# State-only turns: the next chunk's head and the current right hand side moved into the levels, dummy products taken out

**Trace summary.** The page is one execution under the profiler, slowest core; times in us unless marked ns, Lnnn a source line. Parts: engine busy times, 40 slices in busy tenths (PEclk is TensorE's granted clock), DMA queues, the critical chain, the costliest instruction groups (busy, mean ns, idle before and its releaser), DMA issues. The chain is left out here.

```text
span 1499.7 us, 40886 instructions; the slowest of 8 cores (1469.3 to 1499.7 us)
## 1 busy us (share of the span) xinstructions
PE 1327.4 (89%) x17969; PEld 1190.4 (79%) x17969; DVE 816.0 (54%) x1835; ACT 568.2 (38%) x1069; POOL 357.0 (24%) x315
## 2 busy tenths in 40 slices
PE   5899999999868889888898988998788779899996
PEld 5899999999866767777777777775666559799996
DVE  4566456679324565555554555554453356666742
ACT  4201111123235445455455554543424125444441
POOL 1100000067412343323322233332342320200001
PEclk9899999999987998889888889987876679899998
DMA  5622312247420000000000000011000076255640
GB/s 157 186 78 85 107 53 76 77 127 182 126 80 24 25 26 25 25 25 25 26 25 14 14 25 26 26 37 41 3 8 3 7 208 209 89 193 182 213 155 30
DMA packets 81905, 114.10 MB, mean 76 GB/s; under 512 B 13696, under 2 KB 65280, under 8 KB 81728
## 3 DMA queue, kind: packets, MB, share of 16 engines
q1 hardware_dynamic: 81728, 111.49, 24.7%
HBM read 92.86 MB, written 18.61 MB: 74 GB/s over the span
## 5 line engine op out<-in xcount | busy, mean ns | idle before, releaser
L63 PE MATMUL a_pp<-a_xh,a_wh 128*128 128x280 f32 (+1 forms) x512 | 161.6, 316 | 3.9 <-DVE a_raw L455 2.2
L65 PE MATMUL a_pp<-a_xh,a_wl 128*128 128x280 f32 (+1 forms) x512 | 159.7, 312 | 0.0
L64 PE MATMUL a_pp<-a_xl,a_wh 128*128 128x280 f32 (+1 forms) x512 | 159.6, 312 | 0.0
L991 ACT ACTIVATE b_t<-b_pB 128x512 f16<-128x512 f32 (+1 forms) x164 | 97.0, 592 | 98.1 <-PE b_pB L1706 96.8
L1974 DVE TENSOR_TENSOR c_wl<-k_masked,c_wh 128x1024 fp32r<-128x1024 f32 (+1 forms) x76 | 99.3, 1309 | 42.8 <-ACT c_wh L1931 40.8
L63 PE MATMUL a_pp<-f_xh,a_wh 128*128 128x384 f32 (+1 forms) x312 | 102.7, 329 | 20.5 <-DVE a_wl L228 20.5
L1931 ACT ACTIVATE c_wh<-k_masked 128x1024 fp32r<-128x1024 f32 (+1 forms) x76 | 85.6, 1129 | 80.6 <-PE c_pb L65 30.0
L63 PEld LDWEIGHTS a_pp<-a_xh,a_wh 128*128 128x128 f32 x512 | 97.8, 191 | 5.3 <-POOL a_wl L228 3.9
L64 PE MATMUL a_pp<-f_xl,a_wh 128*128 128x384 f32 (+1 forms) x312 | 101.6, 326 | 0.0
L65 PE MATMUL a_pp<-f_xh,a_wl 128*128 128x384 f32 (+1 forms) x312 | 101.5, 325 | 0.0
L64 PEld LDWEIGHTS a_pp<-a_xl,a_wh 128*128 128x128 f32 x512 | 97.7, 191 | 0.3 <-issue 0.3
(11 more groups left out here) (344 smaller groups left out, 3800.4 us busy)
## 6 DMA issues: line engine op xcount, KB each, us to landing
k_masked<-in_w_ffn_in SPq DMA_DIRECT2D x44, 512.0 KB, 3.8
a_wraw<-in_w_in SPq DMA_DIRECT2D x38, 512.0 KB, 5.1
f_space<-s_fm SPq DMA_DIRECT2D x14, 832.0 KB, 5.3
k_masked<-in_w_ffn_out SPq DMA_DIRECT2D x16, 704.0 KB, 4.3
s_fm<-a_out SPq DMA_DIRECT2D x52, 192.0 KB, 1.9
f_space<-in_xT SPq DMA_DIRECT2D x16, 384.0 KB, 6.8
s_fm<-a_out SPq DMA_DIRECT2D x33, 128.0 KB, 1.8
k_masked<-in_w_branch SPq DMA_DIRECT2D x8, 512.0 KB, 5.6
```

The lines of the kernel that those rows point to most:

```text
L63: pe.matmul(out, lhs[0], rhs[0], start=first, stop=False)
L64: pe.matmul(out, lhs[0], rhs[1], start=False, stop=False)
L65: return pe.matmul(out, lhs[1], rhs[0], start=False, stop=last)
L991: act.activation(t16[0:n, g, :, :, 0:w], pair(g)[0:n, :, :, 0:w], ACT.Copy).then_inc(S["tc"], 1)
```

**Timings so far.**

| what | before |
|---|---|
| median of 3 runs | 1504.31 us (1501.78 to 1506.35) |
| the profiled execution's own time | 1501.7 us |
| its span (slowest core) | 1499.7 us (cores 1469.3 to 1499.7) |
| mean granted TensorE clock, core 0 | 0.893 of full speed |
| TensorE (PE) busy | 1327.4 us, 89% |
| VectorE (DVE) busy | 816.0 us, 54% |
| ScalarE (ACT) busy | 568.2 us, 38% |
| GpSimd (POOL) busy | 357.0 us, 24% |

**Computes.**

```python
a = jax.nn.sigmoid(iclr_bias + xa @ w_iclr_up)
kk = heads(k * k_k)
kk = kk / jnp.maximum(jnp.sqrt(jnp.sum(kk * kk, axis=-1, keepdims=True)), 1e-12)
k = k * (1.0 + (a - 1.0) * k_a)
...
def step(s, inp):
    r_t, w_t, k_t, v_t, kk_t, a_t = inp
    sa = jnp.einsum('bhvk,bhk->bhv', s, -kk_t)
    s = (s * w_t[:, :, None, :]
         + sa[..., None] * (kk_t * a_t)[:, :, None, :]
         + v_t[..., None] * k_t[:, :, None, :])
    return s, jnp.einsum('bhvk,bhk->bhv', s, r_t)
```

**Patch.** The next chunk's key sums, rates, unit keys, scaled rows, keys and value transposes move into `between`, at earlier steps than before or from the tail; so do the current chunk's `from_state` and `inner`. The rates and the spread norms pass through half a bank of `pA` in two halves, in place of `pD`. The inverse norms are no longer copied out wide on VectorE: the products take them as a broadcast operand. The masked keys (heads 0 to 7) are issued ahead of the corrections. On GpSimd the next chunk's key squares come ahead of `first_level`, and `keys` and `scaled_keys` stand on either side of `carry_state`. All calls of `keep_clock` in the state-only turns are gone. Left out of the diff below: the helpers' signatures and semaphore counts, GpSimd's branch for full turns, and the split of `scaled_rows` into `betas`, `alphas` and `scaled_betas`.

```diff
@@ -843,14 +851,19 @@
+                if t < NT and calm(t):
+                    if not early:
+                        key_squares(t + 1)
+                    key_norms(t + 1)
                 if n:
                     for g in range(3):
                         low_part(t, g, n)
                 if t < NT and calm(t):
-                    key_squares(t + 1)
-                    key_norms(t + 1)
+                    keys(t + 1)
                 if q >= 0:
                     carry_state(q, u2, n2)
+                if t < NT and calm(t):
+                    scaled_keys(t + 1)
                 if t == 2:
                     for w in (0, 2):
                         pool.memset(m3[:, :, :, w], 0.0).then_inc(S["m3p"], 1)
...
@@ -1013,21 +1022,34 @@
 
             def between(t, u, q, l, g):
 
+                if (l, g) == (0, 0):
+                    head_in(t + 1)
                 if not full(t):
-                    if (l, g) == (0, 2):
+                    if (l, g) == (0, 2) and q >= 0:
+                        take(q, low, 0, "lu", "xs2")
+                    if (l, g) == (1, 0):
                         keep_keys(t, u, P)
-                    if (l, g) == (1, 0) and q >= 0:
-                        take(q, low, 0, "lu", "xs2")
-                    if (l, g) == (1, 1):
+                    if (l, g) == (1, 2):
                         keep_rows(t, u, P)
+                if (l, g) == (1, 0):
+                    rates(t + 1, range(0, 3))
                 if (l, g) == (1, 2):
-                    head_in(t + 1)
+                    rates(t + 1, range(3, RB))
+                if (l, g) == (2, 0):
+                    key_scales(t + 1, range(0, 2))
+                if (l, g) == (2, 1):
+                    head_decay(t + 1)
                 if (l, g) == (2, 2):
-                    head_decay(t + 1)
+                    key_scales(t + 1, range(2, 4))
+                if (l, g) == (3, 0):
+                    key_scales(t + 1, range(4, RB))
+                if (l, g) == (3, 1):
+                    exponential(t + 1, em, -1.0, "em")
+                if (l, g) == (3, 2):
+                    act.wait_ge(S["sn"], done(t - 1))
+                    exponential(t + 1, ep, 1.0, "ep")
                 if (l, g) == (4, 0):
-                    exponentials(t + 1)
-                if (l, g) == (4, 1):
-                    rates(t + 1)
+                    keep_values(t + 1, 1 - u, size(t + 1))
 
             def keep_values(t, u, n):
                 act.wait_ge(S["vt"], done(t))
...
@@ -1224,16 +1248,22 @@
                         masked_keys(t, u, 2)
                     if (l, g) == (1, 2) and q >= 0:
                         take(q, low, "u2", "us2")
+                if (l, g) == (0, 2):
+                    sums_kept(t + 1)
                 if (l, g) == (3, 0):
                     decays_made(t + 1)
-                if (l, g) == (2, 0):
-                    sums_kept(t + 1)
+                    unit_keys(t + 1, range(0, 1))
                 if (l, g) == (3, 1) and q >= 0:
                     take_state(q, 1 - u, P)
                 if (l, g) == (3, 2):
-                    inverse_norms(t + 1)
+                    unit_keys(t + 1, range(1, 2))
+                    scale_state(t, u)
+                if (l, g) == (4, 0):
+                    betas(t + 1, 1 - u, size(t + 1))
+                if (l, g) == (4, 1):
+                    alphas(t + 1, 1 - u, size(t + 1))
                 if (l, g) == (4, 2):
-                    scale_state(t, u)
+                    scaled_betas(t + 1, 1 - u, size(t + 1))
 
             def masked_head(t, u, h, n):
...
@@ -1418,21 +1449,26 @@
                 two = q >= 0
                 outputs = two and full(q)
                 if two and n:
+                    if ahead(t) and not full(t):
+                        pe.wait_ge(S["al"], done(t))
+                        pe.wait_ge(S["vts"], done(t))
+                        pe.wait_ge(S["ke"], done(t))
+                        masked_keys(t, u, range(8))
                     for g in range(3):
                         correction(q, g, n2)
-                    if ahead(t):
-                        keep_clock(pA[:, 1], 2)
-                    pe.wait_ge(S["s0c"], done(q))
-                    pe.wait_ge(S["kn"], done(t))
-                    from_state(pD, u2, 0, n2)
-                    inner(u2, range(0, 6) if full(t) else range(H), n2)
+                    if not calm(q):
+                        pe.wait_ge(S["s0c"], done(q))
+                        pe.wait_ge(S["kn"], both(t))
+                        from_state(pD, u2, 0, n2)
+                        inner(u2, range(0, 6), n2)
                 if n and not ahead(t):
                     values(t)
                 if n and full(t):
                     pe.wait_ge(S["ttf"], done(3 * t - 1))
                     pe.wait_ge(S["ke"], done(t))
                     turn6(lambda b: blk(pB, b, P, P, n), lambda b: ke[:, b, 0:n], n, "ket", True)
-                    inner(u2, range(6, H), n2)
+                    if not calm(q):
+                        inner(u2, range(6, H), n2)
                     pe.wait_ge(S["be"], done(t))
                     pe.wait_ge(S["vts"], done(t))
                     turn6(lambda b: blk(pC, b, P, P, n), lambda b: be[:, b, 0:n], n, "bet", True)
...
@@ -1466,19 +1502,16 @@
                     for g in range(2):
                         first_product(t, 0, g, n)
                 elif n:
-                    if ahead(t):
-                        keep_clock(pA[:, 1], 2)
                     pe.wait_ge(S["be"], done(t))
                     pe.wait_ge(S["al"], done(t))
                     pe.wait_ge(S["ttf"], done(3 * q + 1))
                     masked_rows(t, u, range(8))
                     pe.wait_ge(S["ttf"], done(3 * q + 2))
                     masked_rows(t, u, range(8, H))
-                    pe.wait_ge(S["vts"], done(t))
-                    pe.wait_ge(S["ke"], done(t))
-                    if ahead(t):
-                        keep_clock(pC[:, 1], 2)
-                    masked_keys(t, u, range(8))
+                    if not ahead(t):
+                        pe.wait_ge(S["vts"], done(t))
+                        pe.wait_ge(S["ke"], done(t))
+                        masked_keys(t, u, range(8))
                     transposed(t, 0, n)
                     transposed(t, 1, n)
                     first_product(t, 0, 0, n)
...
@@ -1516,11 +1549,9 @@
                         if g == 0 and t < NT and not calm(t):
                             rate_products(t + 1, range(RB))
                     if t < NT:
-                        if calm(t):
-                            values(t + 1)
-                        else:
+                        if not calm(t):
                             head_decays(t + 1)
-                        spread_norms(t + 1)
+                            spread_norms(t + 1, range(RB))
                     else:
                         pe.wait_ge(S["s0c"], done(t))
                         pe.wait_ge(S["ol"], done(fx(q)))
...
@@ -1538,42 +1569,53 @@
             def between(t, u, q, l, g):
 
                 u2 = 1 - u
+                if (l, g) == (0, 1):
+                    key_sums(t + 1, range(RB))
                 if not full(t):
-                    if (l, g) == (0, 0):
+                    if (l, g) == (0, 1):
                         pe.wait_ge(S["km3"], done(3 * t + 1))
                         masked_keys(t, u, range(8, H))
-                    if (l, g) == (0, 1):
-                        pe.wait_ge(S["km3"], done(3 * t + 2))
-                        turn6(lambda b: blk(pC, b), lambda b: ke[:, b], P, "ket", True)
                     if (l, g) == (0, 2) and q >= 0:
                         pass_on(q, u2)
                     if (l, g) == (1, 0):
+                        pe.wait_ge(S["km3"], done(3 * t + 2))
+                        turn6(lambda b: blk(pC, b), lambda b: ke[:, b], P, "ket", True)
+                    if (l, g) == (1, 1) and q >= 0:
+                        solve_rest(q, u2)
+                    if (l, g) == (1, 2):
                         pe.wait_ge(S["kets"], done(t))
                         turn6(lambda b: blk(pC, b), lambda b: be[:, b], P, "bet", True)
-                    if (l, g) == (1, 1) and q >= 0:
-                        solve_rest(q, u2)
+                if (l, g) == (1, 0):
+                    rate_products(t + 1, range(0, 3))
                 if (l, g) == (1, 2):
-                    key_sums(t + 1, range(RB))
+                    rate_products(t + 1, range(3, RB))
                 if (l, g) == (2, 0):
                     decay_products(t + 1, range(0, 1))
                 if (l, g) == (2, 1):
                     decay_products(t + 1, range(1, 2))
-                if (l, g) == (2, 2) and q >= 0:
-                    states(q, u2, P, range(0, 3))
+                if (l, g) == (2, 2):
+                    spread_norms(t + 1, range(0, 3))
+                    if q >= 0:
```

(95 more changed lines are left out.)

34 lines of the change are left out of this document (14 added, 20 removed).

**Estimate beforehand.** State-only turns were taken as bound by TensorE's order of work. About 6 us saved in the tail, 3.5 us back in the levels, net 3.1 us a turn; 14 x 3.1 = 43 us, so 1504.3 - 43 = 1461 us, range 1430 to 1498.

**After the run.** Change in run time: +9.8%.

The changed kernel takes 1650.95 us (median of 4 runs, 1650.4 to 1652.6) against 1505.33 us before in the same comparison: a ratio of 1.0978, with a 95% interval of 1.0955 to 1.1001. It is 9.8% slower.

A forecast was written before the change was run, and what follows sets the result against it.

The forecast's parts named there:

- The tail shrinks from 11.4 us to 5 or 6 us: Tail of a state-only turn, last level's products to next masked rows: 5 to 6 us in place of 11.4.
- Net gain of 3.1 us a turn: State-only turn: about 6 us leave the tail, 3.5 us come back in the levels, masked keys' wait half offset.
- The moved pieces: Value transposes, spread norms, products from the state, inner products: 5.55 us into the levels, roughly 2 us of them into gaps.
- The named terms: Per turn: about 6 us gone from the tail, 3.5 us come back in the levels.
- half of the wait that the moved masked keys open: Between masked rows and transposes: a wait left open, about half offset by everything else starting earlier; no size given.
- 14 x 3.1 us: 13 turns with dummies, 41.2 us apart, plus the border turn, each gain 3.1 us: 43 us off 1504.3.
- The products on zeros are 2.3 us of a wait and need no more counting: Dummies, 6 a turn at 0.377 us: 2.3 us of TensorE time, mostly inside the tail's wait, not counted again.
- The other side: Clock falls without dummies, long operations delay levels: turns give back 4 us, 0.9 more than gained; 1517 us; slower 0.12.
- an open wait that the prediction had named: Wait between masked rows and transposes, left open by the moved masked keys; about half offset by the earlier start.
- long VectorE operations that delay the levels: In the levels: long VectorE and ScalarE operations delay the short ones each level waits for; no separate size.

**Why the prediction was wrong.**

- **The main cause.** TensorE's granted clock. In twelve turns its mean was 0.70 in place of 0.88, and a turn took 51.3 us in place of 41.2. The change made the start of the levels thin. Products of two columns (1.50 us) now stand there, followed by many small products and no longer by products of 384 columns. Behind them TensorE waits 1.19 us for VectorE, and ahead of them 1.23 and 0.67 us for GpSimd. Somewhere in this stretch the clock falls, and it stays at half for 20 to 27 us. With the new order of the early levels alone put into the kernel before, which kept everything else, it took 1600.8 us in place of 1502.0, 99 us of loss. With the masked keys of four heads alone put back ahead of the two-column products, which ends the 1.19 us wait, the changed kernel's ratio to the kernel before fell from 1.098 to 1.060, 56 us.
- **The tail shrinks from 11.4 us to 5 or 6 us: nearly right.** It measured 6.3 us from the last level's products to the next masked rows, 5.1 us less.
- **Net gain of 3.1 us a turn: wrong, even with the clock left out.** This is the step that failed. The moved pieces were to fill gaps for 2 us, and 3.5 of 6 us were to come back. The named terms then leave 2.5 us, less half of the wait that the moved masked keys open, and not 3.1. What came back was nearly all of it. With the clock at 1.00 throughout, a turn of the kernel before took 37.9 us. The changed kernel with the masked keys of four heads put back took 37.4 us. With the collision of VectorE and GpSimd also taken away and products on zeros in the tail it took 37.7 us. So the gain is 0.2 to 0.5 us, and nearly all of the 5.1 us that the tail lost stands in the levels again. That is an estimate, as the two tails were read with 3.4 and 2.3 us of half clock in them. The changed kernel itself has no turn at full clock.
- **The clock was put at nothing.** The sum "14 x 3.1 us" subtracts from turns of 41.2 us, a mean at clock 0.88, as if the granted clock would stay the same. Half clock made up 24% of that time, and 60% in the changed kernel.
- **The products on zeros are 2.3 us of a wait and need no more counting: wrong.** Taken out of the kernel before, and nothing else, they cost 28 us (ratio 1.0194), though removing them removes work. But they are a fifth of the loss; put back in the tail of the changed kernel they returned nothing (1677.6 us, ratio 1.105).
- **The other side, "open waits let the granted clock fall", 1517 us: right in kind, mis-sized.** It was priced at 0.9 us a turn net, and measured 10.1 us. In nine of twelve turns the clock did fall behind an open wait that the prediction had named, where the masked keys had stood between masked rows and transposes. It had not seen that the early levels behind it had become thin as well, so that a fall lasts until behind the products of 384 columns, 20 to 27 us later, and each small product on the way takes longer. It also named long VectorE operations that delay the levels; the one that mattered was the scaled state, 1.86 us in place of 0.55 beside GpSimd's scaled keys, and ordering the two gave back 20 us (ratio 1.0843).
- **Not settled.** How the loss divides between the two-column products, the waits on either side of them and the transposes that moved to later steps with them. With the three edits (masked keys back, collision taken away, products on zeros in the tail) and four more products on zeros right ahead of the two-column products the kernel took 1531.4 us against 1502.0, and 1590 to 1630 us without these four. That run and the one with the 1.19 us wait taken away show that the two-column products and that wait both count. But no run had the wait without these products, or the transposes moved alone. What kept the run with the four products above the kernel before was not tried.

The Trainium skill describes such a fall in "TensorE: Matmul & The Clock Gate", section "A second HAM failure mode: psum-queue depth-cycling": TensorE idles so briefly and so often between groups of products that its clock goes up and down. The trace agrees that short gaps can go with it: in the 10 us ahead of the fall at 711.4 us TensorE's longest wait was 1.23 us. It adds the 1.50 us of two-column products.

**What to carry to other kernels.**

Where TensorE is near its bound and its clock moves, a schedule is judged by the clock first: take the mean granted clock of the stretch from the windows, and ask of each step that a change makes thinner (few columns, or a wait) what follows it and how soon dense products come. Put thin products directly ahead of dense ones, not ahead of many small ones: with products of 384 columns right behind them the two-column products were followed by 3.4 us of half clock, with small products behind them by 20 us (two places compared; no run moved these products alone). And compare two arrangements at the same granted clock before one is called faster: 37.7 us looks 3.5 us better than a mean turn of 41.2 us, but a turn of the kernel before at full clock took 37.9 us. When a product and the operation of another engine that needs it are moved, look at what stands between them in both orders: here a 1.5 us piece between two halves of the masked keys stopped VectorE, and through it the levels.

**What the runs showed of the hardware.**

- One program in one execution had turns of 37.7 us at clock 1.00 on core 0 and a mean turn of 47.2 us, at clock 0.77, on core 1 of the same die; their spans were 1504.1 and 1588.1 us. So a small change can move the time by far more than its work: an edit that ends a wait of 1.19 us gave back 56 us over 14 turns, 4.0 us a turn.
- A busy TensorE did not bring the clock back by itself: it was busy for 19.1 of 20.2 us, mostly with small products, at clock 0.50 throughout (the ends of its products are modelled).
- Adding products on zeros made a kernel faster: 1531 us with four of 512 columns a turn, 1590 to 1630 us without.
- VectorE's operation on two SBUF inputs took 1.86 us beside GpSimd and 0.55 us alone.
